# A wait of the matrix engine for its own transposes, ahead of the next products

**Trace summary.** One profiled execution on the slowest core, in us unless ns is written; L12 is line 12 of the kernel. 1 busy time (PEld: TensorE's weight loads), 2 busy tenths in 40 slices (PEclk: granted clock), 3 DMA queues, 4 the chain that ended last, 5 costly groups with the idle time before them and its releaser, 6 DMA issues.

```text
span 1208.0 us, 23432 instructions
## 1 busy us (share of the span) xinstructions
PE 1186.0 (98%) x9627; PEld 1149.4 (95%) x9627; DVE 871.3 (72%) x1159; ACT 645.1 (53%) x869; POOL 117.8 (10%) x178
## 2 busy tenths in 40 slices
PE   8999999999999999999999999999999989999998
PEld 8999999999998999999999999999988769999998
DVE  5776888768776897778899888876577567745443
ACT  7557566633447566633558554433456675543432
POOL 0000010111124011110200001110000240000000
PEclk9999999999999999999999999999999999999999
DMA  9442587887772587887844649875545405565351
GB/s 332 158 175 71 185 292 258 309 292 239 255 262 71 178 285 270 298 291 260 309 141 141 208 145 309 292 244 199 204 160 189 139 1 173 177 209 170 125 194 68
DMA packets 150010, 249.99 MB, mean 207 GB/s; under 512 B 5505, under 2 KB 80618, under 8 KB 149930
## 3 DMA queue, kind: packets, MB, share of 16 engines
q1 hardware_dynamic: 135810, 198.21, 48.6%
q0 software_dynamic: 13952, 50.60, 11.6%
q10 hardware_dynamic: 168, 0.04, 0.0%
HBM read 247.79 MB, written 1.05 MB: 206 GB/s over the span
## 4 chain that ended last, share of the span: by engine, by line
PE 86%; DVE 8%; ACT 3%; issue 1%; POOL 1%; ACTq 0%; DVEq 0%; POOLq 0%
PE ps L2129 26%; PE ps L2131 26%; PE ps L2130 26%; DVE w_lo L1253 4%; PE ps L2397 2%; PE ps L2267 1%; DVE scratch L1730 1%; PE ps L2379 1%; PE ps L2183 1%; ACT h_both L810 1%; PE ps L2366 1%; POOL sb_u L630 0%; PE ps L2210 0%; PE ps L2697 0%; DVE xT L1421 0%
## 5 line engine op out<-in xcount | busy, mean ns | idle before, releaser
L1253 DVE TENSOR_TENSOR w_lo<-raw,w_hi 128x2048 fp32r<-128x2048 f32 (+4 forms) x196 | 412.6, 2144 | 102.9 <-ACT w_hi L743 102.6
L743 ACT ACTIVATE w_hi<-raw 128x2048 fp32r<-128x2048 f32 (+4 forms) x196 | 342.0, 1790 | 169.0 <-PE ps L2131 168.9
L2129 PE MATMUL ps<-h_both,w_hi 128*128 128x256 f32 (+1 forms) x1296 | 364.0, 281 | 2.5 <-issue 1.1
L2131 PE MATMUL ps<-h_both,w_lo 128*128 128x256 f32 (+1 forms) x1296 | 361.4, 279 | 0.0
L2130 PE MATMUL ps<-h_both,w_hi 128*128 128x256 f32 (+1 forms) x1296 | 361.4, 279 | 0.0
L2129 PEld LDWEIGHTS ps<-h_both,w_hi 128*128 128x128 f32 (+1 forms) x1296 | 242.8, 187 | 4.0 <-issue 3.5
L2130 PEld LDWEIGHTS ps<-h_both,w_hi 128*128 128x128 f32 (+1 forms) x1296 | 245.4, 189 | 0.1
L2131 PEld LDWEIGHTS ps<-h_both,w_lo 128*128 128x128 f32 (+1 forms) x1296 | 242.8, 187 | 0.0
L2129 PE MATMUL ps<-a_both,w_hi 128*128 128x256 f32 x864 | 242.1, 280 | 0.0
L2131 PE MATMUL ps<-a_both,w_lo 128*128 128x256 f32 x864 | 241.4, 279 | 0.0
L2130 PE MATMUL ps<-a_both,w_hi 128*128 128x256 f32 x864 | 241.3, 279 | 0.0
(11 more groups left out here) (423 smaller groups left out, 1867.5 us busy)
## 6 DMA issues: line engine op xcount, KB each, us to landing
ada_raw<-in_l_ada_w POOLq DMA_DIRECT2D x96, 512.0 KB, 6.8
raw<-in_mlp_w_up SPq DMA_DIRECT2D x32, 1024.0 KB, 7.3
raw<-in_mlp_w_down SPq DMA_DIRECT2D x32, 1024.0 KB, 6.7
raw<-in_l_ffn_w_gate SPq DMA_DIRECT2D x22, 1024.0 KB, 5.4
raw<-in_l_ffn_w_up SPq DMA_DIRECT2D x22, 1024.0 KB, 7.9
raw<-in_l_ffn_w_down SPq DMA_DIRECT2D x16, 768.0 KB, 5.9
raw<-in_l_w_qkv SPq DMA_DIRECT2D x12, 1024.0 KB, 6.8
raw<-in_l_w_in SPq DMA_DIRECT2D x10, 1024.0 KB, 6.4
```

Of the source, the lines that this page charges most:

```text
L743: nc.scalar.activation(w_hi[:, s.slot, cut], raw[:, s.slot, cut], ACT.Copy).then_inc(split_hi, 1)
L1253: nc.vector.tensor_tensor(w_lo[:, s.slot, cut], raw[:, s.slot, cut], w_hi[:, s.slot, cut].bitcast(F32), ALU.subtract).then_inc(split_lo, 1)
L2129: nc.tensor.matmul(to, sh, mh, start=first, stop=False, skip_group_check=True)
L2131: return nc.tensor.matmul(to, sl, mh, start=False, stop=last, skip_group_check=True)
```

**Starting point.**

- median of 3 runs: 1201.35 us (1201.15 to 1203.7)
- profiled execution: 1209.61 us, span 1208.0 us
- PE (TensorE matmul) busy: 1186.0 us, 98% of the span
- DVE (VectorE) busy: 871.3 us, 72%
- ACT (ScalarE) busy: 645.1 us, 53%
- POOL (GpSimd) busy: 117.8 us, 10%
- granted clock of TensorE: 0.9 or more of full speed in each of 40 slices

**Task.**

```python
def ada_modulation(c, ada_w, ada_b):            # ada_w is (1024, 6144), for each of two layers
    m = jax.nn.silu(c) @ ada_w + ada_b
    return jnp.split(m, N_MOD, axis=-1)

def squared_relu_mlp(h, w_up, w_down):          # first block, two layers, width 4096
    a = jax.nn.relu(h @ w_up)
    return (a * a) @ w_down

def swiglu(h, w_gate, w_up, w_down):            # second block, two layers, width 2816
    return (jax.nn.silu(h @ w_gate) * (h @ w_up)) @ w_down
```

**Modification.** After a call of `ada_reduce`, TensorE waits for the semaphore that the fourth transpose of the group counts up. This stands in `two_bank_slot` wherever that is given a group (three calls in each of the two up loops, three in the gate and up loop, and one in its slot 10) and in the two down stages (four calls in each). The calls of `ada_reduce` right after `as_chunks_arrive` in `mlp`, at the end of `mlp`, in the "swa" stage and behind `down(0)` keep their form.

```diff
@@ two_bank_slot @@
                 for b in range(2):
                     if b and reduce is not None:
                         ada_reduce(reduce)
+
+                        pe.wait_ge(ada_reduced, reduce + 1)
                     wait_acc(b, turn(phase, j, i, step) - apart)
                     features(s, b, [at_col((2 * b + q) * P) for q in range(2)], hi, lo).then_inc(parts_done, 1)
@@ mlp @@
                             if b == 1 and j % 2 == 0:
                                 ada_reduce(ADA_GROUP[f"down{l}"] + 2 * i + j // 2 - 1)
+                                pe.wait_ge(ada_reduced, ADA_GROUP[f"down{l}"] + 2 * i + j // 2)
                             features(s, DOWN_BANKS[i][b], [at_col((2 * b + q) * P) for q in range(2)], a_hi, a_lo,
                                      first=j == 0, last=j == 3, chunk=KD * j).then_inc(parts_done, 1)
```

**After the run.** Change in run time: +0.42%.

The changed kernel takes 1208.62 us (1205.47 to 1215.38, 20 runs), against 1203.44 us (1201.08 to 1209.94, 20 runs) for the kernel before on the same chip. The ratio is 1.0042, with a 95% interval of 1.0026 to 1.0059: slower by 0.0042 x 1203.44 = 5.1 us (3.1 to 7.1 us).

The account below looks back on a forecast made before the run. The prediction took the matrix engine, busy 98% of the span, to bound the touched stages. Eighteen pauses of 0.32 us give 5.8 us, and 1201.35 + 5.8 is about 1207 us, with a range of 1204 to 1210.5 us.

Parts of the forecast that it names:

- The matrix engine bounds these stages and has hardly any slack into which a pause could sink: Stages the change touches: matrix engine busy 98% of the span, waiting only 0.6 us for the weights' low halves.
- Eighteen pauses: Added waits: three per up loop, four per down stage, three in the gate and up loop, one for its last slot.
- The next weight load moves behind the end of the last transpose, plus 0.05 to 0.1 us for the signal: Behind each group of transposes: the load moves from 154.66 to about 155.00, by 0.34 us.
- Some of the 0.09 us that the first product loses behind the transposes may overlap the pause: First product behind a group: overlap possible, so each pause counts 0.25 to 0.4 us, middle 0.32 us.
- The sum: 5.8 us: All touched groups: eighteen pauses of 0.32 us each add 5.8 us to the kernel's time.
- The rival: Splits and copies run ahead during pauses, later unseen stalls shrink equally; time near 1201.5 us; chance within 0.2%: 0.10.

**Why the prediction was right.**

The main cause of the slowdown is the completion of the fourth transpose, which products used to overlap and now wait out: 0.32 us in each of 18 groups, 5.8 us in all, on an engine without slack. Measured: 1.0042 times the kernel before (1.0026 to 1.0059), or 5.1 us. That a real wait is needed for it is shown by two runs. With the same 18 waits asking for a signal that had come long before, the kernel took 1.0001 times the time before (0.9973 to 1.0028), and the second product behind the transposes started 0.56 us after they began, as in the kernel before, against 0.88 us with the change (means of 18 groups). With each of the four transposes waited for, it took 1.0154 times the time before (1.0107 to 1.0202), and with those 72 waits again asking for old signals, 0.9996 times (0.9967 to 1.0024).

Point by point:

- *The matrix engine bounds these stages and has hardly any slack into which a pause could sink.* Right. Its waits for the low halves of the weights were 0.6 us before and 0.3 us after in these products, so that there was next to nothing to give back. The chain that ended last carried the matrix engine at 86% before and 89% after.
- *Eighteen pauses.* Right: the trace after lists 18 waits of weight loads for the transposes.
- *The next weight load moves behind the end of the last transpose, plus 0.05 to 0.1 us for the signal.* Right, at the lower edge. In the changed kernel one group's transposes were recorded from 171.69 to 172.29, and the load started at 172.34, 0.05 us later. Counted from the first transpose, the load moved from 0.33 to 0.65 us, by 0.33 us before rounding, against a forecast of 0.34 us. The Trainium skill, "Perfetto Trace Analysis", section "Tensor Engine Instruction (MATMUL, LD_WEIGHTS)", says that this recorded end is estimated from the instruction's size, and that the signal follows the acknowledgement of PSUM; by that, the 0.05 us is a distance from an estimated point and not the signal's own time. No run here tests that point: waiting for the third transpose instead of the fourth cut the pause by 0.11 us, one distance between transposes, but an error common to all recorded ends would drop out of that difference.
- *Some of the 0.09 us that the first product loses behind the transposes may overlap the pause.* It did not: the first product took 0.22 us to the second with the wait and 0.20 us without. The forecast had taken 0.34 us for the load and 0.32 us for the group, 0.02 us less for this overlap. What was measured is 0.33 us for the load, 0.30 us for the first product, as it no longer starts 0.03 us behind its load, and 0.32 us for the second. So the 0.32 us of the forecast was met, but its last 0.02 us by luck.
- *The sum: 5.8 us.* By the trace 18 x 0.32 = 5.8 us, by the clock 5.1 us (3.1 to 7.1). The forecast time of 1207 us started from a median of 1201.35 us from three runs. The times of the kernel before fall into two heaps, 1201.1 to 1203.7 and 1206.1 to 1209.9 us, and these three lay in the lower one. Over twenty the kernel before took 1203.44 us, 2.1 us more; the added time was some 0.6 us less than forecast, and the measured 1208.62 us lies 1.6 us above the forecast. The forecast of the time itself was helped by luck: in another set of 19 runs the kernel before had a median of 1206.12 us, and 5.1 us on top of that would have left the range of 1204 to 1210.5 us.
- *The rival, that later stalls shrink by as much and the time stays near 1201.5 us.* It did not come: the interval of the ratio lies wholly above 1, and both heaps of times moved by 5 us. Pauses can be given back, though, and not only by other waits: with the wait put on the third transpose, the profiled execution held 3.8 us of pauses and yet took 673.7 us from the first group to the last, against 674.0 us before, as more of its products ran at the shorter of two distances (last section).

The Trainium skill, "TensorE: Matmul & The Clock Gate", section "Step-by-step: what each phase is for", says that the drain of one matmul overlaps the fill of the next, which is why a stream goes faster than a single matmul's latency. The traces agree in that: with each transpose waited for, they started 0.33 to 0.39 us apart, and 0.11 us apart without the waits.

**What to carry to other kernels.**

A wait of TensorE for its own last matmul turns the overlapped tail of that matmul into idle time: here 0.32 us each, behind a 128x128 transpose and ahead of a product. To cost it, find where the next weight load starts now, and where the awaited matmul's recorded end plus a few hundredths of a microsecond would put it. Here the load stood at the start of the last transpose, so it moved by 0.27 us of transpose and 0.05 to 0.06 us. Multiply by the number of such waits, and look whether the engine has waits nearby that would give it back. A wait for a signal that has long come cost nothing that could be measured, even with 72 of them (0.9967 to 1.0024); so if such an order is needed, a wait placed where the signal is already there is the form to try, which was shown here with the group before and not with a wait for the same group moved later.

**What was not expected of the hardware.**

The distance between products has two levels at the same granted clock, 1.00, and it changes at breaks in the stream, such as a group of transposes. Over the stretch from 1080 to 1130 us, in which TensorE does nothing but products in code that no variant touches, the columns being the stretch, its length, PE busy (count of matmuls started), PEclk, DMA share and GB/s, the kernel before gave the first row and the changed one the second (the kernels with 72 waits show 427 as well, the two others 444):

```profile
1080.00:1130.00 50.00, 50.00 (x427) 1.00 0.58 184
```

```profile
1080.00:1130.00 50.00, 50.00 (x444) 1.00 0.58 184
```

That is 50 / 427 = 0.117 us against 50 / 444 = 0.113 us per product, 4%, at equal DMA traffic. Within one execution the levels take turns. Starts of the transposes of groups 1 to 4 in the kernel before:

```profile
171.72 0.60 PE L2183 MATMUL ps<-ident,scratch 128*128 128x128 f32 x4
194.77 0.60 PE L2183 MATMUL ps<-ident,scratch 128*128 128x128 f32 x4
217.01 0.60 PE L2183 MATMUL ps<-ident,scratch 128*128 128x128 f32 x4
240.06 0.60 PE L2183 MATMUL ps<-ident,scratch 128*128 128x128 f32 x4
```

These are 23.05, 22.24 and 23.05 us for the same 196 matmuls. With the wait at the same places they are 23.37, 22.53 and 23.38 us: each is 0.3 us longer, and the turn-taking goes on. In the kernel with every transpose waited for, the six passes between the groups at 172.22 and 312.46 took 23.37 or 23.38 us each, which is the short pass of 22.24 us and 1.16 us of pauses, less 0.03 us.

The levels were not the same in all kernels, so what pauses cost in an execution need not be their own length. A pass is the way from one group of transposes to the next, and a long one of 196 matmuls is 0.81 us longer than a short one. Of the 18 passes behind the groups that the change touches, 8 were short in the kernel before, 9 with the change, 14 with the third transpose waited for, and all 18 with each transpose waited for. With the change, the 18 passes together grew by 4.9 us, which is about 5.8 us of pauses less 0.8 us for one long pass fewer; but 9 were short as well in the kernel whose 18 waits asked for old signals, so that this one pass can't be put down to the pauses. With the third transpose waited for they shrank by 1.0 us (3.8 us of pauses, six long passes fewer), and with each transpose waited for they grew by 12.7 us (20.9 us of pauses, ten long passes fewer). Each kernel has one trace, so whether a kind of break chooses the level, as these counts suggest, is not shown.

The level accounts for a scatter of the size seen. Near the end, 1392 matmuls run without a break. Their first and last starts, in the kernel before and then in the changed one:

```profile
1037.02 0.36 PE L2129 MATMUL ps<-h_both,w_hi 128*128 128x256 f32 x1 [0.71 <-issue]
...
1200.92 0.28 PE L2131 MATMUL ps<-a_both,w_lo 128*128 128x256 f32 x1
```

```profile
1039.90 0.36 PE L2129 MATMUL ps<-h_both,w_hi 128*128 128x256 f32 x1 [0.71 <-issue]
...
1197.64 0.28 PE L2131 MATMUL ps<-a_both,w_lo 128*128 128x256 f32 x1
```

That is 163.9 us against 157.7 us for the same products, 6.2 us, and in each of the other four kernels one of these two lengths. The part from the last group of transposes on took 379.7 us (before), 377.9 us (each transpose waited for) and 377.9 us (72 waits for old signals) in the executions with 427, and 372.3 us (the change), 371.7 us (18 waits for old signals) and 371.8 us (third transpose) in those with 444. The 20 times of the kernel before fall into two heaps, 1201.1 to 1203.7 and 1206.1 to 1209.9 us, with means 5.9 us apart. That the heaps are these two levels fits, but is not shown: every kernel has one trace, and the kernel with each transpose waited for had the long distance there in the fastest of its 4 runs. What sets the level was not tried and stays open; since it moves an execution by more than the change does, two single profiles could not have judged this change by their spans.
